# Output projection of a hybrid attention layer by one level of Strassen's scheme

### What is the reference?

```python
proj = einsum('bsd,de->bse', rms_norm(x, g_pre), w_in)   # q, k, v, gate of three head groups
out_a, out_b, out_m = moba_attention(...), forgetting_attention(...), memory_attention(...)
y = concatenate([merge_heads(out_a) * silu(ga),
                 merge_heads(out_b) * silu(gb),
                 merge_heads(out_m) * silu(gm)], axis=-1)
o = einsum('bse,ed->bsd', y, w_out)
x = x + rms_norm(o, g_post)
```

### Which lines change?

The output projection is computed in two groups `g` of 1024 output columns. In each, `y` (two token halves by two halves of 1024 features) and `w_out` (two feature halves by two column halves) are combined into seven products. The operands of `y` are formed in float32 in the places of the token operands: `A`, `D`, `F` are quarters of `y`, `B`, `C`, `E`, `G` come from four additions of 128x2048, and all seven are split by ScalarE and VectorE in pieces of up to 128x2048. `w_out` operands pass through the same ring of three slots. A product has four steps (`SUBS`), a step has 2 token blocks x 2 row tiles x 3 = 12 matmuls of 128x128 by 128x512, and there are 2 x 7 x 4 = 56 steps, 672 matmuls. `ADDED_BY_DMA` is empty, so the 32 sums of `w_out` (128x1024 each, products `B`, `C`, `E`, `F`) are VectorE additions. There are 28 loads of `w_out` pieces (512 KB) in each group, as some are loaded again. `y` comes back from DRAM in six loads of up to 1 MB, as `y` of some quarters is needed twice, and the last head's tile is written in three places. Results are combined in PSUM: `out_c` is seeded with the negated product `A`, the products `B` and `C` are copied out by ScalarE and taken in by VectorE, and results are squared and multiplied by `g_post` as they are finished. The last product is computed one token block after the other, and the rows of `x` have four buffers in place of two. Outside this stage a table has moved in SBUF with its wait, and the unused path for GpSimd pieces is gone. The core of the diff:

```diff
 LATE = {TOK_B: 0, TOK_C: 1, TOK_E: 2, TOK_G: 3}
+Y_PART = {TOK_A: (0, 0), TOK_B: (0, 0), TOK_D: (1, 0), TOK_E: (0, 1), TOK_F: (1, 1), TOK_G: (1, 0)}
+Y_ORDER = [TOK_A, TOK_D, TOK_B, TOK_C, TOK_G, TOK_E, TOK_F]
...
+         for j in ((0, 2, 3, 1) if (g, i) == (0, TOK_D) else range(SUBS))]
+STEP_OF = {step: n for n, step in enumerate(STEPS)}
+ADDED_BY_DMA = ()
+OUT_SUMS = [step for step in STEPS if step[1] in SUM_OF and step[1] not in ADDED_BY_DMA]
+RAW_USES = [(g, i) for g in range(OUT_GROUPS) for i in OUT_ORDER[g]
+            if i in (TOK_D, TOK_G) or i in (TOK_B, TOK_E, TOK_F) and i not in ADDED_BY_DMA]
+OUT_PART = {TOK_B: (1, 1), TOK_D: (0, 1), TOK_E: (1, 0), TOK_F: (0, 1), TOK_G: (1, 1)}
+LAST_STEPS = len(STEPS) - SUBS
...
+        def out_slot(step):
+            return extra if step == STEPS[-1] else ring[:, out_operand(step) % RING]
+        def out_weights(step):
+            _, i, j = step
+            return {TOK_A: first_w, TOK_E: first_w, TOK_D: None, TOK_G: None}.get(i, other_w)[j] \
+                if i not in (TOK_D, TOK_G) else raw[:, j]
...
+            def load_piece(g, i, j):
+                use = RAW_USES.index((g, i))
+                if use == 0:
+                    sp.wait_ge(lo_done, operand(last_pair, TOK_G) + 1)
+                else:
+                    h, k = RAW_USES[use - 1]
+                    if k in (TOK_D, TOK_G):
+                        sp.wait_ge(lo_done, out_operand((h, k, j)) + 1)
+                    else:
+                        sp.wait_ge(sum_done, out_sum_count((h, k, j)))
+                sp.dma_start(as_rows(raw[:, j]), w_out_piece(g, *OUT_PART[i], j)).then_inc(piece_landed[j], 16)
...
+            def load_y(i):
+                k, t = Y_PART[i]
+                sp.wait_ge(used, operand(last_pair, i) + 1)
+                for e0, e1 in ((0, LAST_TILE), (LAST_TILE + 1, KH)) if k else ((0, KH),):
+                    sp.dma_start(token_f32(i)[:, e0:e1], y_dram_v[:, KH * k + e0:KH * k + e1, T2 * t:T2 * (t + 1)]
+                                 ).then_inc(y_landed[i], 16)
...
+            def out_passes(g, i, j, b, bank):
+                w = out_slot((g, i, j)).rearrange("p h (e n) -> p h e n", e=2)
+                hi, lo = token_operand(i)
+                cols = slice(P * b, P * (b + 1))
+                for e in range(2):
+                    k = 2 * j + e
+                    last = three(bank[b][:], (hi[:, k, cols], lo[:, k, cols]), (w[:, 0, e], w[:, 1, e]),
+                                 i in (TOK_A, TOK_B) and k == 0, k == KH - 1)
                 return last
-            for c in range(OCH):
-                if c == 0:
+            def before_product(g, i):
+                if g == 0:
+                    n = Y_ORDER.index(i)
+                    pe.wait_ge(y_ready, n + 1 if n < 2 else n + 2)
+                if i == TOK_A and g == 0:
+                    second_taken(pe, last_pair - 1)
+                if i == TOK_B and g == 0:
                     first_taken(pe, last_pair, 0)
                     first_taken(pe, last_pair, 1)
-                    second_taken(pe, last_pair - 1)
-                if c >= 2:
-                    pe.wait_ge(o_copied, QB * (c - 1))
-                blocks = [(p, s) for p in range(OPC) for s in range(QB)]
-                if c == OCH - 1:
-                    blocks = ([(p, s) for p in range(OPC) for s in (0, 1)] + [(p, 2) for p in range(OPC)]
-                              + [(p, 3) for p in range(OPC)])
-                for p, s in blocks:
-                    if s == 0:
-                        pe.wait_ge(lo_done, lo_count(out_operand(c, p))[1])
-                        if c == 0:
-                            pe.wait_ge(y_ready, p + 1)
-                    if c == 0 and p == 0 and s == 1:
+                if i == TOK_A and g == 1:
+                    pe.wait_ge(y_raw, NH)
+                    pe.wait_ge(v_ready, last_head.v + 1)
+                if i == TOK_B and g == 1:
+                    pe.wait_ge(o_gained, result_count(0, TOK_F, 1))
+                if i in (TOK_D, TOK_C):
...
+                    before_product(g, i)
+                    for b in range(2):
+                        for k in range(SUBS):
+                            if b == 0:
+                                pe.wait_ge(lo_done, out_operand((g, i, k)) + 1)
+                            last = out_passes(g, i, k, b, bank)
+                        last.then_inc(block_done, 1)
+                if n >= LAST_STEPS:
...
-                        if p < OPC - 1:
-                            last.then_inc(out_used, 1)
-                        if c == 0 and p == 0:
-                            turn_v(last_head)
-                            turn_probs(last_head, 1)
-                        if c == 0 and p == 1:
-                            turn_probs(last_head, 2)
-                        if c == 0 and p == 3:
-                            prob_times_v(last_head)
+                    last = out_passes(g, i, j, b, bank)
+                last.then_inc(used, 1)
...
+            def hi_out(step):
+                g, i, j = step
+                n = out_operand(step)
+                if i == TOK_A:
+                    act.wait_ge(first_landed[j], 16 * (g + 1))
+                elif i in (TOK_D, TOK_G):
+                    act.wait_ge(piece_landed[j], piece_count(g, i))
+                elif i in ADDED_BY_DMA:
+                    act.wait_ge((first_added if i == TOK_E else other_added)[j], added_count(g, i))
                 else:
-                    act.wait_ge(o_done, QB * c)
-                hi(out_operand(c, p), wout_split[p][:, 0], raw_tile(m))
+                    act.wait_ge(sum_done, out_sum_count(step))
+                if step == STEPS[-1]:
+                    act.wait_ge(lo_done, out_operand((g, TOK_F, 1)) + 1)
+                else:
+                    act.wait_ge(used, n - RING + 1)
+                hi(n, out_slot(step)[:, 0], out_weights(step))
...
+            def hi_y(i, e0=0, e1=KH):
+                k, _ = Y_PART.get(i, (0, 0))
+                dst = token_operand(i)[0]
+                act.activation(dst[:, e0:e1], token_f32(i)[:, e0:e1], ACTF.Copy, scale=-1.0 if i == TOK_A else 1.0
+                               ).then_inc(y_split, 1)
...
+                    if g == 0:
+                        act.wait_ge(bank_marked, 2)
+                    else:
+                        act.wait_ge(o_gained, result_count(g - 1, TOK_D, 1))
+                    for b in range(2):
+                        act.activation(out_c[b][:], out_d[g][b][:], ACTF.Copy, scale=-1.0).then_inc(out_seeded, 1)
+                if i == TOK_B:
+                    act.wait_ge(used, product_end(g, i))
+                    if g == 0:
+                        act.wait_ge(pv_done, NH)
+                    else:
+                        act.wait_ge(out_last, 2 * g)
+                    for b in range(2):
+                        act.activation(out_five[:, b], out_e[b][:], ACTF.Copy, scale=-1.0).then_inc(out_five_taken, 1)
+                if i == TOK_C:
+                    act.wait_ge(used, product_end(g, i))
+                    if g > 0:
+                        act.wait_ge(out_less_six, 2 * g)
+                    for b in range(2):
+                        act.activation(out_six[:, b], out_d[g][b][:], ACTF.Copy).then_inc(out_six_taken, 1)
+                if i in (TOK_D, TOK_E, TOK_F, TOK_G):
+                    square(g, i, 0)
+                    square(g, i, 1)
...
+            def y_work(n):
+                if n == 0:
+                    hi_v(last_head.v, kv[:, 2 * S:3 * S], pt_ps[1][:])
+                    act.wait_ge(y_landed[TOK_D], 32)
+                    hi_y(TOK_D, 0, LAST_TILE)
+                    hi_y(TOK_D, LAST_TILE + 1, KH)
+                if n in (1, 2):
+                    hi_pt(last_head, n)
+                if n == 5:
+                    act.wait_ge(y_raw, NH)
+                    hi_y(TOK_D, LAST_TILE, LAST_TILE + 1)
+                    act.wait_ge(y_sum, 1)
+                    hi_y(TOK_B)
+                if n == 7:
...
+            def add_out(step):
+                g, i, j = step
+                if step not in OUT_SUMS:
+                    return
+                if i == TOK_C:
+                    dve.wait_ge(lo_done, out_operand((g, TOK_B, j)) + 1)
+                    other = first_w[j]
+                else:
+                    dve.wait_ge(piece_landed[j], piece_count(g, i))
+                    other = raw[:, j]
+                    if i == TOK_B:
+                        dve.wait_ge(other_landed[j], 16 * (g + 1))
+                    else:
+                        dve.wait_ge(sum_done, out_sum_count((g, TOK_C, j)))
+                        dve.wait_ge(lo_done, out_operand((g, TOK_C if i == TOK_F else TOK_A, j)) + 1)
+                sum_ = out_weights(step)
+                dve.tensor_tensor(sum_, sum_, other, ALU.add).then_inc(sum_done, 1)
+            def lo_out(step):
+                dve.wait_ge(hi_done, out_operand(step) + 1)
```

(173 more changed lines are left out.)

361 lines of the change are left out of this document (191 added, 170 removed).

### What did one profiled run look like?

How to read it: one execution, slowest core, us unless ns; L and a number is a source line. 1 busy time by engine, 2 the same in 40 slices (tenths; PEclk the granted TensorE clock), 3 DMA queues, 4 the chain that set the end, 5 groups by cost and what they waited for, 6 DMA issues and landing times.

```text
span 934.3 us, 16316 instructions
## 1 busy us (share of the span) xinstructions
PE 901.8 (97%) x6619; PEld 856.4 (92%) x6619; DVE 649.8 (70%) x940; ACT 474.3 (51%) x862; POOL 79.0 (8%) x71
## 2 busy tenths in 40 slices
PE   8997998999999999999999999999999799999996
PEld 5887998999999999999999999999999788888885
DVE  4889978888777777777777777777777653532324
ACT  5786555555545455555555554546464552541311
POOL 0000508600000000000020201011110000000000
PEclk9999999999999999999999999999999999999999
DMA  9951424343334333343434352525252717632016
GB/s 301 290 137 46 127 78 102 102 115 102 102 102 103 102 102 102 103 105 99 114 91 120 85 136 72 148 66 145 70 136 82 260 65 284 234 91 68 0 47 224
DMA packets 155312, 113.42 MB, mean 121 GB/s; under 512 B 6041, under 2 KB 137145, under 8 KB 154086
## 3 DMA queue, kind: packets, MB, share of 16 engines
q1 hardware_dynamic: 154950, 111.34, 41.9%
q10 hardware_dynamic: 288, 1.05, 0.4%
HBM read 104.22 MB, written 9.73 MB: 122 GB/s over the span
## 4 chain that ended last, share of the span: by engine, by line
PE 81%; DVE 10%; ACT 4%; issue 3%; DVEq 0%; POOL 0%; ACTq 0%; POOLq 0%
PE d_ps L540 12%; PE d_ps L542 12%; PE d_ps L541 12%; PE e_ps L540 6%; PE e_ps L542 6%; PE e_ps L541 6%; PE c_ps L540 3%; PE c_ps L542 3%; PE c_ps L541 3%; PE pt_ps L688 3%; DVE ring L1208 3%; PE score_ps L541 2%; PE score_ps L540 2%; PE score_ps L542 2%; DVE sums L1237 2%
## 5 line engine op out<-in xcount | busy, mean ns | idle before, releaser
L1208 DVE TENSOR_TENSOR ring<-sums,ring 128x1024 fp32r<-128x1024 f32 x112 | 140.4, 1255 | 95.7 <-ACT ring L859 95.0
L540 PE MATMUL d_ps<-tok_hi,ring 128*128 128x256 f32 x672 | 191.2, 285 | 2.9 <-DVE ring L1208 2.9
L542 PE MATMUL d_ps<-tok_lo,ring 128*128 128x256 f32 x672 | 190.1, 283 | 0.0
L541 PE MATMUL d_ps<-tok_hi,ring 128*128 128x256 f32 x672 | 190.1, 283 | 0.0
L1208 DVE TENSOR_TENSOR ring<-raw,ring 128x1024 fp32r<-128x1024 f32 x100 | 124.5, 1249 | 45.2 <-ACT ring L859 45.2
L540 PEld LDWEIGHTS d_ps<-tok_hi,ring 128*128 128x128 f32 x672 | 128.9, 192 | 3.3 <-issue 3.3
L859 ACT ACTIVATE ring<-sums 128x1024 fp32r<-128x1024 f32 x112 | 117.9, 1052 | 22.0 <-DVE sums L1237 20.4
L541 PEld LDWEIGHTS d_ps<-tok_hi,ring 128*128 128x128 f32 x672 | 129.0, 192 | 0.0
L542 PEld LDWEIGHTS d_ps<-tok_lo,ring 128*128 128x128 f32 x672 | 128.9, 192 | 0.0
L859 ACT ACTIVATE ring<-raw 128x1024 fp32r<-128x1024 f32 x100 | 105.2, 1058 | 37.5 <-PE d_ps L542 37.5
L1208 DVE TENSOR_TENSOR wout_split<-raw,wout_split 128x1024 fp32r<-128x1024 f32 x32 | 39.1, 1224 | 71.8 <-ACT wout_split L859 71.2
(11 more groups left out here) (279 smaller groups left out, 2281.0 us busy)
## 6 DMA issues: line engine op xcount, KB each, us to landing
raw<-in_w_in_dram SPq DMA_DIRECT2D x112, 512.0 KB, 5.5
raw<-in_w_out_dram SPq DMA_DIRECT2D x32, 512.0 KB, 5.6
raw<-in_w_mem_kv_dram SPq DMA_DIRECT2D x16, 512.0 KB, 8.3
stage<-in_x_dram SPq DMA_DIRECT2D x4, 1024.0 KB, 9.2
xres<-in_x_dram SPq DMA_DIRECT2D x4, 1024.0 KB, 8.3
out_dram<-o_sb SPq DMA_DIRECT2D x16, 256.0 KB, 3.3
y_dram<-ybuf SPq DMA_DIRECT2D x15, 256.0 KB, 2.3
y_f<-y_dram SPq DMA_DIRECT2D x15, 256.0 KB, 5.2
```

Of the source, the lines that this page charges most:

```text
L540: pe.matmul(dst, lhs[0], rhs[0], start=start, stop=False, skip_group_check=True)
L541: pe.matmul(dst, lhs[1], rhs[0], start=False, stop=False, skip_group_check=True)
L542: return pe.matmul(dst, lhs[0], rhs[1], start=False, stop=stop, skip_group_check=True)
L1208: return dve.tensor_tensor(dst, a_, hi_.bitcast(F32), ALU.subtract)
```

### What were the times without the change?

| what | before |
|---|---|
| median of three runs | 935.07 us |
| the profiled execution's own time | 936.1 us |
| its span in the profile | 934.3 us |
| TensorE busy (matmuls) | 901.8 us, 97% |
| VectorE busy | 649.8 us, 70% |
| ScalarE busy | 474.3 us, 51% |
| GpSimd busy | 79.0 us, 8% |
| HBM traffic | 104.22 MB read, 9.73 MB written |

### Faster or slower?

Change in run time: +1.1%.

The kernel takes 945.85 us (median of four runs, 945.34 to 946.87), the kernel before 935.48 us in the runs beside it. The ratio is 1.0112, with a 95% interval of 1.0095 to 1.013: about 10.4 us slower. I had forecast 931 us, and the range of 921 to 943 us doesn't hold the time.

What follows compares the result with a forecast made beforehand. TensorE was taken to set the end where the change acts. Fewer matmuls and the start take 26 us off, waits, bank hand-over, second group and tail return 22: 935 - 26 + 22 = 931 us, range 921 to 943 us.

Steps and rivals of the forecast that it cites:

- what it put in for TensorE's stops: Output projection: 16 us of waits on VectorE's work, 3 us for handing over banks, 1 us for the second group.
- 96 matmuls fewer are 21 us less: Output projection on TensorE: 768 matmuls down to 672, at 0.222 us each, about 21 us off the path.
- The start saves 5 us: Stage start: most of TensorE's 4.8 us wait for y's first split goes, as that split moves into the input projection.
- 16 us of waits by VectorE's load, 3 for banks and 1 later: TensorE waits 16 us, first before B, then from C into E; bank hand-over adds 3 us, second group 1 us.
- 64 us of work against 47 us of matmuls and attention: First 16 steps: VectorE has about 64 us of work, against 43 us on TensorE plus some 4 us of attention.
- 3 us for all handing over of banks: Copies ahead of E and the seeding ahead of D add about 3 us.
- The clock: TensorE's clock falls after pauses; named only within the slower case of about 942 us, with no size of its own.
- the way to the other side: y's operand chain stops TensorE before B, C, G, E some 30 us, clock falls: about 942 us; slower overall 0.35.
- The tail costs 2 us: Kernel end: four row blocks' passes and last gains chain on VectorE after the seventh product, 2 us behind the old tail.
- The lengths of VectorE's single instructions: On VectorE: about 2.35 us per 128x2048 y piece, 1.22 us per weight split, 1.25 us per weight sum.

### Why was the prediction wrong?

The prediction was 931 us and the kernel took 945.85. The main cause of the slower time is VectorE's extra work in the first 16 of the 56 steps, placed in a fixed order between weight splits: nine sums and splits of y at 2.28 us and a dozen sums of `w_out` at 1.22 us. TensorE stood still for 23.6 us in this stage, 20.8 of them by the start of product E (the fifth of the first group), and low clock and slow restarts took some 7 us more than before, against 21.8 us saved by 96 fewer matmuls. With the `w_out` sums cut to 64 of 1024 columns the kernel took 937.07 us, with five low parts of y moved to ScalarE 937.64 us, with both, two load waits and a part of the tail taken away 925.36 us, and with one y split moved later on top 921.59 us. The step of the prediction that failed is what it put in for TensorE's stops: 20 us, where 30.8 came, 23.6 of gaps and 7 of which the sum had no term.

- **96 matmuls fewer are 21 us less: right.** They are 21.8 us: where nothing was missing, 12 matmuls took 2.72 us, as in the kernel before. With everything named above taken away the kernel took 921.6 us, 14.3 less than the one before, with 8 us of gaps still in its stage.

- **The start saves 5 us: mis-sized.** The first matmul came 2.8 us sooner. The old wait of 4.8 us had gone, but the first operand's split, 2.28 us on VectorE, stood right ahead of the first matmul and made a new one of 2.0 us.

- **16 us of waits by VectorE's load, 3 for banks and 1 later: the kind was right, the sum of gaps near by luck.** It came to 23.6 us of gaps: 13.9 within D, ahead of B, ahead of C and within C, 6.9 at the bank copy ahead of E, 2.8 later. I had compared sums: 64 us of work against 47 us of matmuls and attention. But VectorE was busy for 58.7 us of this stretch and idle for 14.7, as it waited for loads and for weight splits: the waits were not its excess of work alone. Three things aren't in such a sum.
  First, position. Counted from 0, B begins at step 8, and its split stands in VectorE's order behind a weight split whose ring slot is freed by the end of step 6. From there ScalarE's half of the weight split (1.06 us), VectorE's half (1.22) and B's split (2.28) take 4.6 us, and step 7 covers 2.7 of them: by this order at least 1.9 us are built in, which is an estimate, as in the profiles something else came last. With the sums short and the load waits gone, 3.5 us were left ahead of B. VectorE ran without a pause up to B's split, with C's sum of y (2.29 us) ahead of it, and idled for 4.46 us shortly after.
  Second, loads. I had taken them to be in time. VectorE waited 4.1 and 2.6 us for two pieces: the first stood last in a queue moving some 360 GB/s, the second was issued late, as its slot was freed late, and took 4.4 us to land. With the four loads for B left out the kernel took 942.06 us, 3.8 less.
  Third, the bank copy. I had put 3 us for all handing over of banks; the copy itself takes 1.06 us. It stood in ScalarE's queue behind a weight split that waited for VectorE, and 6.9 us passed between C's last matmul and E's first. Taking F's split from ahead of it cut this gap to 4.7 us in the kernel after, and from 5.0 to 2.2 us in the one with the four things above taken away. These 2.2 us are one weight split and the copy, 1.06 us each; 2.18 us stood ahead of E in the second group in every run. The Trainium skill's page "TensorE: Matmul & The Clock Gate", section "Architectural detail: the array is 16× 32×32, not 1× 128×128", says that ScalarE and VectorE take their queues strictly in order. The traces agree: no later copy passed the waiting split.

- **The clock: named for the way to the other side, but nothing in the sum, and this is the largest part of the miss with the restarts.** After the gap of 2.4 us ahead of D's last step and again after those of 7.2 and 6.9 us the matmuls ran at 0.43 us in place of 0.23, for 2.9, 3.5 and 5 us. This is the lower of the clock's two levels; the windows there show a granted clock of 0.66 and 0.77. It cost 5.4 us, against 1.5 in the kernel before, and the first matmuls after gaps 1.6 us.

- **The tail costs 2 us: mis-sized.** It cost 4.6 us (13.2 us against 8.6 from the last matmul to the end). The last passes over the four row blocks are one VectorE chain of 4 x 4.34 = 17.4 us. It starts behind a weight split at 924.7 us, when only 7.2 us of matmuls are left. With two row blocks' last passes cut short the kernel took 942.11 us, 3.7 less.

- **The way to the other side was nearly the right story.** I had put it at 942 us: y's operands as one chain over VectorE, ScalarE and the loads, TensorE stopped ahead of B, C, G and E for some 30 us, and the clock down after the pauses. TensorE stopped ahead of B, C and E and within C, but not ahead of G, and the 30.8 us are 23.6 of gaps and 7 of clock and restarts.

The terms account for the miss: 2.2 us at the start, 2.6 us at the tail, and about 10 us in the stage, of which 3.6 are gaps and 7.2 clock, restarts and the like, less 0.8 for the matmuls.

The lengths of VectorE's single instructions were no part of the error: I had put 2.35, 1.22 and 1.25 us, and they took 2.28, 1.22 and 1.22. The Trainium skill's page "VectorE: DVE Perf Modes", section "The TRN2 errata — SBUF-src ops pay a fixed extra latency per instruction", gives (N + 151) / 0.96 ns for a float32 sum of N elements: 2291 ns for 2048, and, as an estimate by the same rule, 1224 for 1024. The traces show 2.28 and 1.22 us.

### What carries over to other kernels?

When work is traded from TensorE to VectorE, compare the two not over the stage but slot by slot, in the order of VectorE's queue: at which step of TensorE does a slot open (ring, raw buffer), and at which step is its product used. Put what isn't needed for ten steps behind what is needed for the next, above all behind the copy that frees or hands over a bank, and on ScalarE's queue too. A saving in matmuls is safe only where VectorE's slots in that very stretch stay below TensorE's step; here that held in the last 40 steps, but for 2.18 us at the hand-over ahead of one product and 0.64 us in the last one, and failed in the first 16.

### What did the runs show of the hardware?

- The same gap of 2.18 us ahead of the same matmul left the granted clock at 1.00 in the kernel after and took it down in the run with F's split moved four steps later (0.87 over 13.4 us, matmuls at 0.43 us for about 3.5 us). In the profiles of the kernel after and its eight changes this happened once in nine, and behind the gap of 2.0 us at the start of the stage twice in nine. A gap of 2 us can thus be free or cost some 1.6 us more.
- VectorE instructions that follow each other without a wait start before the one ahead has ended: sums and splits of 1.22 us start 1.14 us apart (809.23, 810.36, 811.50).
- A wait taken away paid less than its length. 6.7 us of load waits were worth 3.8 us, as waits of the same engine for weight splits grew from 35.4 to 37.5 us. Short sums and these waits together gave 12.7 us, the sum of the two alone (8.8 and 3.8).
- A load of 512 KB took 4.4 us to land from its issue with almost nothing queued ahead of it (767.48 to 771.9) and 9.9 us behind others (755.17 to 765.1), with 353 to 380 GB/s moved from 755 to 761 us.
